# Hybrid decoder step on eight cores: state matrices from Toeplitz kernels, q panels in the pooling stage, eleven places for x

**Trace summary.** The page is one execution under the profiler, slowest core; times in us unless marked ns, Lnnn a source line. Parts: engine busy times, 40 slices in busy tenths (PEclk is TensorE's granted clock), DMA queues, the critical chain, the costliest instruction groups (busy, mean ns, idle before and its releaser), DMA issues.

```text
span 2409.8 us, 39094 instructions; the slowest of 8 cores (2386.5 to 2409.8 us)
## 1 busy us (share of the span) xinstructions
PE 2193.1 (91%) x14258; PEld 1182.5 (49%) x14258; DVE 973.8 (40%) x1758; ACT 513.9 (21%) x1082; POOL 502.1 (21%) x744
## 2 busy tenths in 40 slices
PE   5686886887887799999999999999999999999997
PEld 2343553444443455555555545555555555555467
DVE  4673856456456366232223432222222222222257
ACT  4341331221213311121113321001100011001245
POOL 4735421445455032000000000000000000000100
PEclk9898997898989899999999999999999999999999
DMA  9956681566544215657434434444444344434613
GB/s 238 186 129 114 124 157 23 98 112 116 102 82 91 35 29 104 104 96 195 72 64 76 71 60 65 70 71 65 67 71 70 64 69 70 67 65 70 106 51 126
DMA packets 124747, 219.51 MB, mean 91 GB/s; under 512 B 59152, under 2 KB 77712, under 8 KB 124048
## 3 DMA queue, kind: packets, MB, share of 16 engines
q0 software_dynamic: 43488, 157.86, 39.0%
q1 hardware_dynamic: 64304, 56.79, 8.5%
q10 hardware_dynamic: 16768, 2.36, 0.6%
HBM read 354.80 MB, written 20.02 MB: 156 GB/s over the span
## 4 chain that ended last, share of the span: by engine, by line
PE 79%; DVE 10%; DMA 5%; issue 3%; SPq 1%; ACT 1%; DVEq 0%; ACTq 0%
PE ps L358 75%; DVE arena L1049 6%; DMA arena<-hist 2%; DMA arena<-xP 2%; DVE arena L1057 1%; ACT arena L720 1%; DVE arena L1239 1%; DVE arena L1069 1%; SPq L1760 1%; PE ps L386 1%; DMA arena<-uscr 1%; PE ps L512 0%; PE ps L480 0%; PE ps L479 0%; SPq L1795 0%
## 5 line engine op out<-in xcount | busy, mean ns | idle before, releaser
L358 PE MATMUL ps<-arena 128*128 128x128 bf16 (+3 forms) x12226 | 2012.0, 328 | 90.9 <-DVE arena L1049 81.8
L358 PEld LDWEIGHTS ps<-arena 128*128 128x128 bf16 (+1 forms) x12226 | 1048.5, 100 | 1027.5 <-issue 150.8
L720 ACT ACTIVATE arena<-arena 128x512 bf16<-128x512 f32 (+4 forms) x515 | 257.4, 535 | 999.5 <-DVE arena L1057 864.5
L1049 DVE TENSOR_TENSOR arena<-arena 128x512 f32<-128x512 f32 (+15 forms) x564 | 322.4, 588 | 134.6 <-ACT arena L724 51.7
L1530 POOL TENSOR_TENSOR arena<-arena 128x512 f32<-128x512 f32 (+5 forms) x392 | 306.7, 788 | 191.9 <-PE ps L449 47.6
L1057 DVE SCALAR_TENSOR_TENSOR arena<-ps,arena 128x512 f32<-128x512 f32 (+1 forms) x240 | 133.3, 557 | 447.7 <-PE ps L358 434.9
L720 ACT ACTIVATE arena<-ps,arena 128x512 f32<-128x512 f32 (+4 forms) x253 | 138.2, 560 | 618.5 <-PE ps L358 465.7
L1049 DVE TENSOR_TENSOR arena<-arena,ps 128x512 f32<-128x512 f32 (+2 forms) x216 | 110.6, 513 | 341.0 <-PE ps L358 340.0
L1521 POOL DMA_DIRECT2D arena<-w x120 | 63.3, 528 | 879.3 <-PE ps L358 869.5
L1057 DVE SCALAR_TENSOR_TENSOR arena<-arena,ps 128x512 f32<-128x512 f32 (+2 forms) x144 | 79.6, 553 | 340.7 <-PE ps L358 301.0
L1057 DVE SCALAR_TENSOR_TENSOR arena<-arena 128x128 bf16<-128x128 f32 (+3 forms) x216 | 129.4, 645 | 27.2 <-ACT arena L720 18.8
(11 more groups left out here) (62 smaller groups left out, 509.9 us busy)
## 6 DMA issues: line engine op xcount, KB each, us to landing
arena<-w POOLq DMA_DIRECT2D x128, 512.0 KB, 5.1
arena<-wg POOLq DMA_DIRECT2D x48, 512.0 KB, 6.2
arena<-xM SPq DMA_DIRECT2D x32, 512.0 KB, 8.4
arena<-wb POOLq DMA_DIRECT2D x24, 512.0 KB, 7.2
arena<-xP SPq DMA_DIRECT2D x16, 512.0 KB, 26.8
arena<-wq POOLq DMA_DIRECT2D x16, 512.0 KB, 9.2
arena<-ck POOLq DMA_DIRECT2D x16, 512.0 KB, 6.5
arena<-cv POOLq DMA_DIRECT2D x16, 512.0 KB, 6.9
```

The costliest lines, as they stand in the source:

```text
L358: i = E.matmul(bank(b)[:, 0:n], lhs(kc), rhs(kc), start=kc == 0, stop=kc == kcs - 1)
L720: E.activation(out, in_, func, **kw).then_inc(act.s, act.tick(*key))
L1049: E.tensor_tensor(out, a, b, op).then_inc(dve.s, dve.tick(*key))
```

**Timings so far.**

- time, median of 3: 2408.05 us
- profiled execution, its time: 2411.32 us
- its span, slowest core: 2409.8 us (cores 2386.5 to 2409.8)
- busy: TensorE, VectorE, ScalarE, GpSimd: 2193.1, 973.8, 513.9, 502.1 us
- TensorE busy in 900 to 2200 us: 1294.7 of 1300 us
- longest waits of TensorE in 0 to 1000 us: for VectorE's L1049 76.1 us in 16 waits; for u from DRAM 24.2 us; for the wu panels 23.7 us; for ScalarE's L724 before L529 17.9 us
- DMA packets: 124747, of them 59152 under 512 B

**Task.**

```python
z = rmsnorm(x, norm1_g) @ w_in                # columns: pool 1024 | ssm 1024 | q 1024 | 3 gates
# branch A: 4 groups of 256 channels, trailing windows 2, 4, 8, 16
outs.append((end[..., lo:hi] - start) / cnt - cur[..., lo:hi])
mixed = jnp.einsum('blgc,gcd->blgd', pooled, pool_w)
# branch B: 64 groups of 16 channels, a diagonal complex state of 64 each
bbr = fr[..., None] * br_ - fi[..., None] * bi_
bbi = fr[..., None] * bi_ + fi[..., None] * br_
_, _, hr, hi = lax.associative_scan(_ssm_combine, (a_r, a_i, bu_r, bu_i), axis=1)
y = einsum('blgn,gpn->blgp', hr, C_re) - einsum('blgn,gpn->blgp', hi, C_im)
y = y + D_skip * uf
# branch C: cross attention of q into 256 memory tokens, 4 heads
```

**Patch.** The within-block matrix is no longer formed whole by TensorE and masked by VectorE. It is block-Toeplitz: TensorE makes for each group only its first row of eight 16x16 blocks, with the skip weight added by a small product, ScalarE copies these into Ksb, and sixteen transfers a block lay shifted copies of them into Wb, which was filled with zeros once. The matrices that are transposed become bf16 and their transposes share one bank; Wc becomes a ScalarE copy out of the same coefficient array; the sample part of Hprev is copied by ScalarE, and the first product of the new sample state is made by GpSimd. x has eleven places instead of nine, and the order of its loads and of the writes of u changes. The eight q panels and their products move from between S and M0 into the pooling units. The pooling channels are taken in the order of PC, so that the group with window 16 comes first and the one with window 2 last; hist is asked for a little sooner.

```diff
@@ PC, u_out @@
+PC = [6, 7, 4, 5, 2, 3, 0, 1]
@@ places @@
-    xs = place(MB, [9, 1024])
+    xs = [place(MB + 4096 * k, [1024]) for k in range(9)] + [place(BEND - 2048 - 8192 + 4096 * k, [1024]) for k in range(2)]
@@ pe_prog @@
+        ones('M0')
         u_first('S')
-        ones('M0')
         for mc in range(1, 8):
             u_tile('S', mc)
-        for mc in range(8):
-            q_sample(mc)
         u_first('M0')
         for mc in range(1, 8):
             u_tile('M0', mc)
-            if mc == 1:
+            if mc == 4:
                 ones('M1')
@@ pe_prog, ssm @@
-                E.wait_ge(pool.s, pool.at('Wpp', ch))
+                E.wait_ge(pool.s, pool.at('WaT', ch))
+                b = bk.claim(E, 'Wa', ch)
                 for ri in range(2):
-                    b = bk.claim(E, 'Wa', ch, ri)
                     for j in range(4):
-                        i = E.transpose(bank(b)[:, j * 128:(j + 1) * 128], WaT[:, ri, j, :], identf)
-                    i.then_inc(pe.s, pe.tick('Wa', ch, ri))
-                for h in range(2):
-                    b = bk.claim(E, 'Wb', ch, h)
-                    for gg in range(4):
-                        j, q0 = gg, h * 64
-                        o = bank(b)[:, gg * 128:(gg + 1) * 128]
-                        E.matmul(o, WaT[q0:q0 + 64, 0, j, :], Wpp[q0:q0 + 64, 0, j, :], start=True, stop=False)
-                        i = E.matmul(o, WaT[q0:q0 + 64, 1, j, :], Wpp[q0:q0 + 64, 1, j, :], start=False, stop=True)
-                    i.then_inc(pe.s, pe.tick('Wb', ch, h))
+                        i = E.transpose(bankb(b)[:, (ri * 4 + j) * 128:(ri * 4 + j + 1) * 128], WaT[:, ri, j, :], identb)
+                i.then_inc(pe.s, pe.tick('Wa', ch))
+                E.wait_ge(pool.s, pool.at('CP', ch))
+                b = bk.claim(E, 'K', ch)
+                for j in range(4):
+                    o = bank(b)[0:32, j * 128:(j + 1) * 128]
+                    E.matmul(o, bd[:, 0, j, :], CP[:, 0, j, 0:128], start=True, stop=False)
+                    E.matmul(o, bd[:, 1, j, :], CP[:, 1, j, 0:128], start=False, stop=False)
+                    i = E.matmul(o[:, 0:16], identf[0:32, 0:32], ssmin[ch % 2][0:32, 384 + 16 * j:400 + 16 * j], start=False, stop=True)
+                i.then_inc(pe.s, pe.tick('K', ch))
...
                 yield p + 4.0
-                E.wait_ge(pool.s, pool.at('Wc', ch))
-                E.wait_ge(dve.s, dve.at('Wb', ch))
+                E.wait_ge(kdl.s, kdl.at(ch))
+                E.wait_ge(act.s, act.at('HpS', ch))
@@ pe_prog, memory @@
             for j in range(8):
+                yield U_POOL + j + 1 / 3
+                q_sample(j)
@@ act_prog, ssm @@
+                cp(Ksb.rearrange("p j c -> p (j c)"), bank(bk.of('K', ch))[0:32, :], 'Ksb', ch)
+                bk.free(act, 'K', ch)
+                yield p + 2 / 3
+                if ch > 0:
+                    E.wait_ge(pe.s, pe.at('Y', ch - 1, 3))
+                E.wait_ge(pool.s, pool.at('CP', ch))
+                cp(Wc, CP[:, :, :, 16:144], 'Wc', ch)
+                cp(Hprev[:, :, :, 128:144], ssmin[ch % 2][:, 256:384].rearrange("p (r j s) -> p r j s", r=2, j=4, s=16), 'HpS', ch)
@@ dve_prog, ssm @@
-                yield p
-                if ch > 0:
-                    E.wait_ge(pe.s, pe.at('Y', ch - 1, 3))
-                for h in range(2):
-                    E.wait_ge(pe.s, pe.at('Wb', ch, h))
-                    dv = s4(dt1.rearrange("p j c -> p (j c)"), 4, 128)
-                    tt(dv, s4(bank(bk.of('Wb', ch, h)), 4, 128), bc_at(maskf, 1, 4), ALU.mult)
-                    bk.free(dve, 'Wb', ch, h)
-                    for gg in range(4):
-                        g = 2 * gg + h
-                        stt(Wb[:, g, :], identf, Dsp[:, ch * 8 + g:ch * 8 + g + 1], dv[:, gg, :], ALU.mult, ALU.add, 'Wb', ch, after=None if gg == 0 else 0)
@@ dve_prog, pooling @@
-            k = c // 2
+            k = 3 - c // 2
@@ pool_prog, before the side programs @@
-        E.wait_ge(act.s, act.at('piece', 'P1', 7))
-        for j in range(8):
-            load(I['wq'][j], 'qs', j)
@@ pool_prog, memory @@
             for j in range(8):
+                yield U_POOL + j + 1 / 3
+                load(I['wq'][j], 'qs', j)
@@ pool_prog, matrices @@
-                p = 0.0 if ch == 0 else BASE[ch - 1] + 2.7
+                p = 0.0 if ch == 0 else BASE[ch - 1] + 5 / 3
                 yield p
                 if ch == 0:
                     E.wait_ge(dve.s, dve.at('xn', 'M1', 15))
...
+                tt(CP[:, 1], qa9, qb9, ALU.add, 'CP', ch)
+                if ch == 0:
+                    E.wait_ge(pe.s, pe.at('u_all'))
+                    st(Wb, 0.0, 'Wb0')
@@ sp_prog, order of the loads of x @@
-        for i in range(7):
+        for i in range(8):
             x_in('M0', i)
-            u_out('P0', i)
-        u_out('P0', 7)
+            u_out(E, 'P0', i)
         for mc in range(3):
-            u_out('P1', mc)
-        x_in('M0', 7)
-        for mc in range(3, 8):
-            u_out('P1', mc)
-        for i in range(8):
+            x_in('M1', mc)
+        for mc in range(8):
+            u_out(E, 'P1', mc)
+        for i in range(3, 8):
             x_in('M1', i)
@@ sp_prog @@
+        def toeplitz():
+            for ch in range(8):
+                yield BASE[ch] + 0.2
+                E.wait_ge(act.s, act.at('Ksb', ch))
+                if ch == 0:
+                    E.wait_ge(pool.s, pool.at('Wb0'))
+                else:
+                    E.wait_ge(pe.s, pe.at('Y', ch - 1, 3))
+                for s_ in range(8):
+                    for g2_ in range(2):
+                        dst = Wb[s_ * 16:(s_ + 1) * 16, g2_:8:2, s_ * 16:128]
+                        E.dma_start(out=dst, in_=Ksb[g2_ * 16:(g2_ + 1) * 16, :, 0:128 - 16 * s_]).then_inc(kdl.s, kdl.tick(ch, by=16))
@@ sp_prog, pooling @@
-                yield U_POOL + c + 0.1
+                yield U_POOL + c - (0.1 if c == 0 else -0.1)
```

More of the change, by code:

```diff
@@ L119, in emit @@
         ('w1', [64, 128, 2048]), ('w2', [64, 128, 2048]), ('ck', [16, 128, 2048]), ('cv', [16, 128, 2048]),
-        ('ssmin', [8, 128, 384]), ('hist', [8, 128, 256]),
+        ('ssmin', [8, 128, 448]), ('hist', [8, 128, 256]),
     ]:
@@ L179, in emit @@
     rc = Region(0, 4 * KB)
[L180 to L185, removed]
+    consts = rc([416])
+    bgate, pscale, glub = consts[:, 0:48], consts[:, 48:56], consts[:, 56:64]
+    icnt = consts[:, 64:128].rearrange("p (k s c) -> p k s c", k=4, s=8, c=2)
+    g1, g2, gf, gm = (consts[:, 128 + 16 * k:144 + 16 * k] for k in range(4))
+    identf = consts[:, 192:320]
+    ar, ai, ldt = consts[:, 320:352], consts[:, 352:384], consts[:, 384:416]
     bgh, glubh = rc([48]), rc([8])
@@ L214, in emit @@
     HpF = rb([2, 32])
-    ssmin = [rb([384]) for _ in range(2)]
+    ssmin = [rb([448]) for _ in range(2)]
     zg_off = rb.off
-    WaT, Wpp = rb([2, 4, 128]), rb([2, 4, 128])
-    ptmp = rb([2, 4, 128])
+    CP, ptmp = rb([2, 4, 144]), rb([2, 576])
+    WaT = rb([2, 4, 128], BF16)
+    bb, nC, bd = rb([2, 4, 16]), rb([2, 4, 16]), rb([2, 4, 32])
     tab = rb([2, 4, 128])
@@ L251, in emit @@
     rp = Region(zg_off, late)
-    th, lr, Em, einv, t1, t2, t3, sn, cs_, den, fr, fi, xr, irho = (rp([32]) for _ in range(14))
+    th, lr, Em, t1, t2, t3, sn, cs_, den, xr, irho = (rp([32]) for _ in range(11))
     pw2 = rp([2, 32])
@@ L290, in emit @@
     cst, idl = count('consts'), count('ident')
-    xld = [count('x%d' % k) for k in range(9)]
+    xld = [count('x%d' % k) for k in range(11)]
     wul = [count('wu%d' % k) for k in range(8)]
@@ L294, in emit @@
     rng = [count('ring%d' % k) for k in range(NRING)]
-    pwl, ssl, uld = count('poolw'), [count('ssm%d' % k) for k in range(2)], count('u_in')
+    pwl, ssl, uld, kdl = count('poolw'), [count('ssm%d' % k) for k in range(2)], count('u_in'), count('toeplitz')
     zw, zr = count('z_out'), count('z_in')
@@ L347, in slot_of, with u_out @@
         return old.get(('slot',) + key, 0)
+    UE = {}
+    for G in ORDER[0:5]:
+        for mc in range(8):
+            UE[G, mc] = len(UE)
+    def u_out(E, G, mc):
+        k = UE[G, mc]
+        E.wait_ge(*((dve.s, dve.at('ue', G, mc)) if G in ('P0', 'P1') else (act.s, act.at('ue', G, mc))))
+        c0 = {'P0': 0, 'P1': 0, 'M0': 128, 'M1': 128, 'S': 256}[G]
+        s0 = 4 if G in ('P1', 'M1') else 0
+        ns, nc_ = (8, 16) if G == 'S' else (4, 128)
+        dst = bass.AP(uscr.tensor, mc * 128 * 2176 + s0 * 272 + c0, [[2176, 128], [272, ns], [1, nc_]])
+        uw[k % NU].n = 16 * (k // NU)
+        E.dma_start(out=dst, in_=ustg[k % NU][:, 0:ns * nc_].rearrange("p (s c) -> p s c", s=ns, c=nc_)).then_inc(uw[k % NU].s, uw[k % NU].tick(k, by=16))
     def pe_prog(E):
@@ L592, in mix @@
                     b = bk.claim(E, 'mix', g, mc2, t0)
-                    run(b, n, lambda kc: poolw[:, g, kc, mc2 * 128:(mc2 + 1) * 128], lambda kc: pooled[g % 2][:, kc, t0:t0 + n], 2, 'mix', g, mc2, t0)
```

(144 more changed lines are left out.)

105 lines of the change are left out of this document (33 added, 72 removed), and 2 rows, old and new, of the table I.

**Effect.** Slower: a run takes 1.9% more time than it did.

The change made the kernel slower: 2453.39 us, the median of four runs (2450.62 to 2455.61), against 2408.44 us (four runs). The ratio is 1.0191, with a 95% interval of 1.017 to 1.0212. The prediction was 2380 us, faster.

What follows compares the result with a forecast made beforehand. Only the first 900 us change; afterwards TensorE is fully busy and its own work alone counts. Terms: -26 + 8 + 4 - 5 + 3 - 12 = -28 us, so about 2380 us, range 2350 to 2410.

Steps and rivals of the forecast that it cites:

- The head gives back 26 us: Before u is complete: q panels moved out and two more x places recover about 26 of TensorE's 29 us waits.
- The q panels cost 12 us in pooling: Pooling stage: q matmuls moved there add 8 us, partly filling idle time; their transfers beside u's first load add 4.
- The end of pooling gives 5 us: End of pooling, 18.65 us wait: the last block's means lose three of four levels, minus 5 us.
- The 3 us that were added for the first two units' extra levels: Pooling's first two blocks gain levels where VectorE is already busy: plus 3 us.
- The state blocks give 12 us: Forming both matrices: 4.4 us of TensorE falls to about 2.5; 12 us in all, some VectorE relief included.
- The sixteen transfers a block stay hidden: State blocks: sixteen small transfers a block have nearly four units of time and should stay hidden.
- The way to the other side: Pooling contention makes TensorE wait some 30 us longer, head gives only 15: about 2425 us; slower by over 0.5%: 0.11.

**Why the prediction was wrong.**

**The main cause was not in the sum.** The kernel became 45 us slower instead of 28 us faster, and the main cause is the new position of one step in GpSimd's program. The prediction has no term for the order of GpSimd's program. GpSimd both forms the coefficients of the state blocks and asks for all weight panels, in one order, so a wait ahead of a coefficient step also holds back the panels behind it. The change moved a step there that forms a block's rotation table: it had stood 5.34 units behind the start of the block before, and now stands at 3.33 (the printed diff doesn't show this line; a unit is three tiles). The step waits for VectorE's unrotation of that block, which stands at 2.33. So GpSimd used to be free to run 3 units ahead of that point, and now one unit. The ring holds eight panels; the first gate pass uses 3.5 a unit (one wg, half a wb, one ck, one cv), so eight are 2.3 units, and pooling now uses four a unit, so eight are 2. The old lead was more than the ring can hold in these stages, the new one is well below.

With the table step alone put back at 5.34 the kernel took 0.9922 (0.9903 to 0.9942) of the time before, against 1.0191 with the whole change: some 65 us for one position. The two profiles put 19 of them in pooling (the eighth v product, near its end, at 351.6 instead of 370.6 us) and 48 between there and the eighth state block (542.7 instead of 591.1 us). In 380 to 1000 us GpSimd's waits for VectorE's tensor operations had risen from 26.2 us in one wait to 58.7 in five, and its waits for a free ring place had fallen from 236.7 us to 131.9; with the step back they are 16.5 and 241.4. TensorE's waits for panels in the same stretch were 1.4 us before, 50.3 with the whole change and 12.7 with the step back. Not all of them are the table's: of the three longest, 9.57, 11.34 and 11.55 us, the first stands behind a wait of GpSimd for ScalarE's copy of Wc, ahead of the next block's state matrices, and it stays (10.30 us) when the table step is put back.

The Trainium skill, in "DMA: Bandwidth & Descriptors", section "Anatomy of one DMA — SWDGE (gpsimd) path", says that DMA engines do not wait on semaphores and that such a wait happens on the issuing sequencer, before dispatch. The trace agrees: a table step's wait of 18.07 us stands in GpSimd's own timeline, and the next wg panel is asked for only behind that step, at 935.88. TensorE stood for 11.55 us for a wg panel and took up work at 943.71.

```profile
926.32 8.08 POOL L1536 TENSOR_TENSOR arena<-arena 128x512 f32<-128x512 f32 x6 [18.07 <-DVE arena L1070]
...
935.88 0.60 POOL L1527 DMA_DIRECT2D arena<-wg  x1 [0.52 <-issue]
```

**The head gives back 26 us: mis-sized, and half of its reason wrong.** TensorE's two waits there shrank from 28.8 to 20.9 us and u was complete at 194.6 instead of 206.3 us: 11.7 us. The prediction pointed to the full DMA engines (a share of 0.95 in 60 to 120 us) and counted on moving the q panels out, beside the two more places for x, to bring M0 and M1 sooner. With the q panels and products put back into the head of the changed kernel that share was 1.02, and u was complete at 196.2 us; with the two coefficient steps put back too it was 194.4. So moving the panels gave the head 2 us at most, and the gain lies in the rest of the change, the eleven places and the order of loads and products, which no run took apart. The wait of 22 us for u fell to 1.7, which the prediction had not counted, so the first product with u came 32 us sooner. Little of it was kept. The history of the second pooling unit was asked for at 218.44 us, behind u's eight loads and the sixteen Toeplitz transfers in SyncE's queue, landed at 240.3, and TensorE stood for 20.34 us until 254.65. That history is no later than before the change: ScalarE had waited 26.78 us for it until 241.82. So work that came sooner ran into a transfer that didn't. These rows are SyncE's queue in the changed kernel and ScalarE, which waits for the history:

```profile
199.60 4.36 SPq L1781 DMA_DIRECT2D arena<-uscr  x8
204.11 12.54 SPq L1794 DMA_DIRECT2D arena<-arena  x16
...
218.44 0.44 SPq L1831 DMA_DIRECT2D arena<-hist  x1
...
298.39 24.03 SPq L1811 DMA_DIRECT2D zscr<-arena  x8
...
331.41 2.54 SPq L1831 DMA_DIRECT2D arena<-hist  x1
```

```profile
240.40 0.41 ACT L747 COPY arena<-arena 128x256 f32<-128x256 f32 x1 [22.41 <-DMA arena<-hist]
...
339.25 0.42 ACT L747 COPY arena<-arena 128x256 f32<-128x256 f32 x1 [28.00 <-DMA arena<-hist]
```

The last 28.00 us come from eight small stores that took 24.03 us to issue, with 36 KB each; with the table step put back the same eight took 4.53 us. In the changed kernel GpSimd had stood for 26.84 us ahead of the table step, and then asked for nine panels between 275 and 286 us and eight more between 299 and 316, during the stores. With the table step put back it asked for one while the stores were issued. That the panels slow the stores is likely and not shown by itself: with both coefficient steps put back, where there was no such wait of GpSimd, the eight stores took 19.79 us, again with panels asked for beside them.

**The q panels cost 12 us in pooling: mis-sized.** With both coefficient steps back, the kernel with the q panels in the pooling stage took 1.0017 and with them in the head 0.9904, thus some 27 us. Without their transfers but with the products in pooling it took 0.9952: some 16 of the 27 are the transfers, for which the prediction had 4. The size depends on the rest: in the whole change, moving them back gave 8 us only.

**The end of pooling gives 5 us: not seen.** The wait there was 18.65 us and is 20.49. VectorE has three levels fewer to add in the last unit, but it first waits for the pooling state's store. That wait was 4.49 us before and is 20.49, as SyncE issued the store at 375.96, right behind sixteen Toeplitz transfers that it issued from 363.80 on for 10.97 us. The 3 us that were added for the first two units' extra levels were not measured by themselves.

**The state blocks give 12 us: too small.** The matrices of a block take TensorE 3.4 us instead of 4.4, one microsecond less and not two. Yet with the table step back the stretch from the eighth v product to the eighth block is 23.6 us shorter than before (542.7 against 566.3 us), so the relief of VectorE, or of GpSimd, seems to weigh more than was counted; no run had either alone.

**The sixteen transfers a block stay hidden: nearly so.** With fifteen of them left out in each block the kernel took 1.0166 against 1.0191, some 6 us, with overlapping intervals. That the late history at 240 us stood behind them does not make them the cause of the time.

**The way to the other side** was named as contention of weights, u and hist in pooling, with 2425 us. Pooling did get longer: 176.0 us from u's completion to the eighth v product instead of 141.5. But 20 of these 34.5 us (it was 155.7 us with the table step alone put back), and all of the loss behind the eighth v product, came from the order of GpSimd's program.

Open is why the state matrices' step put back too (2.70 instead of 1.67 units) makes the kernel slower again, 1.0017 against 0.9922. Of the 30.5 us between those two profiles, 22 lie before the eighth v product. There ScalarE's waits for the history are 32.47 and 26.85 us instead of 15.93 and 13.82, and the eight small stores ahead of one of these loads took 19.79 us to issue instead of 4.53. Which panels share the DMA engines with the stores and the history is the likely link, and it wasn't tried by itself.

**What to carry to other kernels.**

Where one engine both computes and asks for the weights, every wait in its program is a limit on how far the weights run ahead: for each step, subtract the position where its input is made from the position where the step stands, and compare the difference with what the ring holds, in the same unit, stage by stage. Moving such a step earlier is no free head start, and the busy share of the engine (18% here) says nothing of it. Look at the list of what the loading engine waits for before and after, not only at what TensorE waits for: while it mostly waits for a free place in the ring, the weights are as far ahead as they can be. And a full DMA share in a stretch doesn't say that the transfers hold it up; here the q panels could go back there for 2 us at most.

**What the runs showed of the hardware.**

A store's issue on SyncE's queue is not of constant price: eight transfers of 36 KB took 24.03 us to issue in the changed kernel, one of them 8.68 us by the chain of waits, and 4.53 us with the table step back. GpSimd asked for eight panels of 512 KB during the first and for one during the second. The history load of 128 KB took 21.89 us from issue to landing beside weight panels of 512 KB, against a median of 6.0 us over all eight. The Trainium skill ("DMA: Bandwidth & Descriptors", section "Queues, rings and completion order") says that each DMA engine goes round among the queues that have work, a packet at a time; the slow history load beside the panels is in line with that, though no run here shows the packets.
